# Gain row spread by TensorE, cosine angles ahead of the first norms, masks loaded behind the fifth tile

## The diff under test

The row of gains (`grow`) is loaded to one partition alone, split on VectorE into three bf16 rows whose sum is the float32 row, and spread over the 128 partitions by six matmuls against a row of ones; ScalarE copies the result to `gbc`. The load to 128 partitions is gone. The angles of the cosines are made from the reduced ones of the sines in three steps, not seven, ahead of the first two norms on VectorE, and ScalarE runs all four Sin ahead of the norm of the second tile. The sink logits are loaded earlier, on the semaphore of the positions, and their Exp comes after the second tile's norm. The masks `cbd` are loaded behind the load of the fifth tile of x and the transpose of the third, where before they came behind the load of the fourth tile.

```diff
@@ -214,6 +214,8 @@
         posi = A.place(183808, [128, NT], I32)
         posf = A.place(183872, [128, NT], F32)
         invf = A.place(183936, [128, 32], F32)
+        grow, grest = A.place(192576, [128, D], F32)[0:1], A.place(196672, [128, D], F32)[0:1]
+        g3row = A.place(200768, [128, 3, D], BF16)[0:1]
 
         for k_, n_ in (("cwt", 60), ("alb", 8), ("dtb", 8), ("spx", 256), ("spa", 256), ("g_", 128), ("g3", 192), ("gr", 128), ("gx", 256), ("gxs", 384), ("gtot", 128)):
             A.alloc(k_, [128, n_], F32)
@@ -314,7 +316,7 @@
         d_x = [sem("d_x%d" % i) for i in range(4)]
         d_gm = sem("d_gm")
         d_pos = sem("d_pos")
-        d_snk = sem("d_snk")
+        g_v, g_p = sem("g_v"), sem("g_p")
         d_cw = sem("d_cw")
         d_dn = sem("d_dn")
         d_wo = sem("d_wo")
@@ -328,8 +330,8 @@
         qk_p, qk_v = sem("qk_p"), sem("qk_v")
         ga_mm, ga_a = sem("ga_mm"), sem("ga_a")
         at_k, at_s, at_p, at_o, at_d, at_r, at_e, ao_p, ao_v = (sem("at_" + k) for k in ("k", "s", "p", "o", "d", "r", "e", "tp", "tv"))
-        cv_e, cv_z, cv_dw, cv_mm, cv_x, cv_cm, cv_s, cv_sq, cv_nm, cv_l, cv_n, cv_k, cv_tr, cv_tv = (
-            sem("cv_" + k) for k in ("e", "z", "dw", "mm", "x", "cm", "s", "sq", "nm", "l", "n", "k", "tr", "tv"))
+        cv_z, cv_dw, cv_mm, cv_x, cv_cm, cv_s, cv_sq, cv_nm, cv_l, cv_n, cv_k, cv_tr, cv_tv = (
+            sem("cv_" + k) for k in ("z", "dw", "mm", "x", "cm", "s", "sq", "nm", "l", "n", "k", "tr", "tv"))
         d_sh = [sem("d_sh%d" % i) for i in range(2)]
         dp_v, dp_a, dp_m = sem("dp_v"), sem("dp_a"), sem("dp_m")
         d_gdn, d_cbd, d_scr, d_tab = sem("d_gdn"), sem("d_cbd"), sem("d_scr"), sem("d_tab")
@@ -435,7 +437,7 @@
         def dve_norm(dve, t):
             c = 2 * (t % 8)
             if t == 0:
-                dve.wait_ge(d_gbc, 16)
+                dve.wait_ge(at_k, 1)
             if t == 16:
                 dve.wait_ge(d_gm, 16)
             dve.wait_ge(n_a, 3 * t + 3)
@@ -446,6 +448,11 @@
             dve.scalar_tensor_tensor(out=hbn[t % 3], in0=xbn[t % 4], scalar=small[:, c + 1:c + 2], in1=gbc if t < 16 else gmem, op0=ALU.mult, op1=ALU.mult).then_inc(n_h, 1)
 
         def pe_front(pe):
+            pe.wait_ge(g_v, 5)
+            for i in range(3):
+                for hf in range(2):
+                    ins = pe.matmul(out=bank(4 + hf), lhsT=onesb[0:1, :], rhs=g3row[:, i, CS[hf]], start=i == 0, stop=i == 2)
+            ins.then_inc(g_p, 1)
             for x in FRONT:
                 kind, t, ki = x
                 front_free(pe, x)
@@ -511,17 +518,19 @@
             act.activation(out=Pt[i % 6].rearrange("p g n -> p (g n)"), in_=f_pair("s", a, ki)[:], func=AF.Exp, scale=0.125).then_inc(at_p, 1)
 
         def act_front(act):
-            for t in range(2):
-                act_norm(act, t)
-            act.wait_ge(d_snk, 16)
-            act.activation(out=sink, in_=sink, func=AF.Exp).then_inc(at_k, 1)
+            act_norm(act, 0)
+            act.wait_ge(g_p, 1)
+            act.copy(out=gbc, in_=pbig[2][:]).then_inc(at_k, 1)
             act.wait_ge(r_v, 8)
             act.activation(out=rtab[:, :, 1, 0:32], in_=rr, func=AF.Sin)
-            act.activation(out=rtab[:, :, 1, 32:64], in_=rr, func=AF.Sin, scale=-1.0).then_inc(r_t, 1)
-            act.wait_ge(r_v, 15)
+            act.activation(out=rtab[:, :, 1, 32:64], in_=rr, func=AF.Sin, scale=-1.0)
+            act.wait_ge(r_v, 11)
             for i in range(2):
-                ins = act.activation(out=rtab[:, :, 0, 32 * i:32 * i + 32], in_=rr, func=AF.Sin)
+                ins = act.activation(out=rtab[:, :, 0, 32 * i:32 * i + 32], in_=ang, func=AF.Sin)
             ins.then_inc(r_t, 1)
+            act_norm(act, 1)
+            act.wait_ge(d_pos, 48)
+            act.activation(out=sink, in_=sink, func=AF.Exp).then_inc(at_k, 1)
             for g in range(FB):
                 a = g - S_LAG
                 if g + 2 < NT + 2:
@@ -531,17 +540,35 @@
                         act_exp(act, a, ki)
 
         def dve_front(dve):
-            dve.wait_ge(d_pos, 32)
+            dve.wait_ge(d_gbc, 16)
+            dve.tensor_copy(out=g3row[:, 0], in_=grow).then_inc(g_v, 1)
+            dve.wait_ge(g_v, 1)
+            dve.tensor_tensor(out=grest, in0=grow, in1=g3row[:, 0], op=ALU.subtract).then_inc(g_v, 1)
+            dve.wait_ge(g_v, 2)
+            dve.tensor_copy(out=g3row[:, 1], in_=grest).then_inc(g_v, 1)
+            dve.wait_ge(g_v, 3)
+            dve.tensor_tensor(out=grest, in0=grest, in1=g3row[:, 1], op=ALU.subtract).then_inc(g_v, 1)
+            dve.wait_ge(g_v, 4)
+            dve.tensor_copy(out=g3row[:, 2], in_=grest).then_inc(g_v, 1)
+            dve.wait_ge(d_pos, 48)
             dve.tensor_copy(out=posf, in_=posi).then_inc(r_v, 1)
             dve.wait_ge(r_v, 1)
             dve.tensor_tensor(out=ang, in0=bc(posf.unsqueeze(2), [128, NT, 32]), in1=bc(invf.unsqueeze(1), [128, NT, 32]), op=ALU.mult).then_inc(r_v, 1)
-            dve_angle(dve, 2, False)
-            for t in range(NPT):
+            dve_angle(dve)
+
+            def first(t):
                 dve_norm(dve, t)
                 dve.wait_ge(h_p, t + 1)
                 dve.tensor_copy(out=hT_at(t), in_=f_bank("ht", t, 0)).then_inc(h_v, 1)
-            dve.tensor_scalar(out=ang, in0=ang, scalar1=PI / 2, scalar2=None, op0=ALU.add).then_inc(r_v, 1)
-            dve_angle(dve, 9, True)
+
+            dve.wait_ge(r_v, 8)
+            dve.tensor_scalar(out=kf, in0=rr, scalar1=PI / 2, scalar2=TWO_PI, op0=ALU.is_gt, op1=ALU.mult).then_inc(r_v, 1)
+            dve.wait_ge(r_v, 9)
+            dve.scalar_tensor_tensor(out=ang, in0=rr, scalar=PI / 2, in1=kf, op0=ALU.add, op1=ALU.subtract).then_inc(r_v, 1)
+            dve.wait_ge(r_v, 10)
+            dve.tensor_scalar(out=ang, in0=ang, scalar1=-PI, scalar2=PI, op0=ALU.max, op1=ALU.min).then_inc(r_v, 1)
+            for t in range(NPT):
+                first(t)
             dve.memset(vtokA[:, :, :, 64:65], 1.0)
             for g in range(FB):
                 if 2 <= g < NT:
@@ -549,7 +576,7 @@
                 if tok(g):
                     P = f_pair("a", g, 0)
                     if g == 0:
-                        dve.wait_ge(r_t, 2)
+                        dve.wait_ge(r_t, 1)
                     if g >= 2:
                         dve.wait_ge(a_ad, g - 1)
                     dve.wait_ge(a_mm, g + 1)
@@ -566,7 +593,7 @@
                 if tok(g - V_LAG):
                     t = g - V_LAG
                     if t == 0:
-                        dve.wait_ge(at_k, 1)
+                        dve.wait_ge(at_k, 2)
                     dve.wait_ge(at_o, t + 1)
                     pv = f_pair("v", t, 0)[:].rearrange("p (g n) -> p g n", g=2)[:, :, 0:260].rearrange("p g (j e) -> p g j e", e=65)
                     dn_ = den[t % 2].rearrange("p (g j) -> p g j", g=2)
@@ -602,12 +629,13 @@
 
         def sp_front(sp):
             sp.dma_start(out=xbn[0], in_=x_d[TS[0], :]).then_inc(d_x[0], 16)
+            sp.dma_start(out=grow, in_=gains["g_mix_pre"]).then_inc(d_gbc, 16)
             sp.dma_start(out=posi, in_=pos_d).then_inc(d_pos, 16)
             sp.dma_start(out=invf, in_=cst_c).then_inc(d_pos, 16)
+            sp.dma_start(out=sink, in_=sink_d.partition_broadcast(128)).then_inc(d_pos, 16)
             sp.dma_start(out=cbf, in_=cst_bf).then_inc(d_cst, 16)
-            sp.dma_start(out=gbc, in_=gains["g_mix_pre"].partition_broadcast(128)).then_inc(d_gbc, 16)
             sp.dma_start(out=xbn[1], in_=x_d[TS[1], :]).then_inc(d_x[1], 16)
-            sp.dma_start(out=sink, in_=sink_d.partition_broadcast(128)).then_inc(d_snk, 16)
+
             def turn(u):
                 if u < NPT:
                     return
@@ -623,10 +651,10 @@
                 else:
                     sp.wait_ge(n_h, t - 3)
                 sp.dma_start(out=xbn[t % 4], in_=x_d[TS[t], :] if t < 16 else mem_d[TS[t - 16], :]).then_inc(d_x[t % 4], 16)
-                if t == 3:
-                    sp.dma_start(out=cbd, in_=cst_dn).then_inc(d_cbd, 16)
                 if t >= 4:
                     turn(t - 2)
+                if t == 4:
+                    sp.dma_start(out=cbd, in_=cst_dn).then_inc(d_cbd, 16)
                 if t == 6:
                     sp.dma_start(out=gdnb, in_=gdn_d.partition_broadcast(128)).then_inc(d_gdn, 16)
                     sp.dma_start(out=gmem, in_=gains["g_mem"].partition_broadcast(128)).then_inc(d_gm, 16)
@@ -1414,21 +1442,18 @@
             dve.wait_ge(f_sg, h + 1)
             dve.tensor_tensor(out=aT[(h // 2) % NFF][:, CS[h % 2]], in0=src, in1=sg[h % 2], op=ALU.mult).then_inc(f_at, 1)
 
-        def dve_angle(dve, n, cos):
-
-            dve.wait_ge(r_v, n)
+        def dve_angle(dve):
+            dve.wait_ge(r_v, 2)
             dve.tensor_scalar(out=ai, in0=ang, scalar1=1.0 / TWO_PI, scalar2=None, op0=ALU.mult).then_inc(r_v, 1)
-            dve.wait_ge(r_v, n + 1)
+            dve.wait_ge(r_v, 3)
```

(14 more changed lines are left out.)

## The computation

```python
def _rms_norm(x, gain):                      # x: (8, 2048, 1024) float32
    xf = x.astype(jnp.float32)
    y = xf * lax.rsqrt(jnp.mean(xf * xf, axis=-1, keepdims=True) + EPS)
    return (y * gain.astype(jnp.float32)).astype(x.dtype)

def _rope(x, positions):
    half = x.shape[-1] // 2
    inv_freq = ROPE_THETA ** (-jnp.arange(half, dtype=jnp.float32) / half)
    ang = positions.astype(jnp.float32)[..., None] * inv_freq
    cos = jnp.cos(ang)[:, :, None, :]
    sin = jnp.sin(ang)[:, :, None, :]
    xf = x.astype(jnp.float32)
    x1, x2 = xf[..., :half], xf[..., half:]
    return jnp.concatenate([x1 * cos - x2 * sin, x2 * cos + x1 * sin], axis=-1)
...
h = _rms_norm(x, g_mix_pre[l])
proj = h @ w_in[l]                           # 2832 columns, 784 of them q, k, v and a, b
aq = _rope(aq.reshape(b, s, ATTN_HEADS, ATTN_HEAD_DIM), positions)
ak = _rope(ak.reshape(b, s, ATTN_KV_HEADS, ATTN_HEAD_DIM), positions)
...                                          # then window attention with masks, sink
```

## Baseline

| what | value |
|---|---|
| median of 3 runs | 1254.28 us (1253.43 to 1256.15) |
| profiled execution, its own time | 1256.71 us |
| span of the profiled execution, core 7 (slowest) | 1255.2 us |
| spans of the 8 cores | 1245.5 to 1255.2 us |
| PE busy over the span | 1147.7 us (91%) |
| DVE / ACT / POOL busy | 634.8 (51%) / 615.6 (49%) / 485.9 (39%) us |
| granted TensorE clock, mean of core 7 | 0.975 |
| PE busy, 0 to 20 us / 20 to 34 us / 34 to 50 us | 1.01 / 8.49 / 8.74 us |
| first matmul of the second stage in the chain of waits | 148.85 us |

### One profiled run, no edit

How to read it: one execution, slowest core, us unless ns; L and a number is a source line. 1 busy time by engine, 2 the same in 40 slices (tenths; PEclk the granted TensorE clock), 3 DMA queues, 4 the chain that set the end, 5 groups by cost and what they waited for, 6 DMA issues and landing times.

```text
span 1255.2 us, 23954 instructions; the slowest of 8 cores (1245.5 to 1255.2 us)
## 1 busy us (share of the span) xinstructions
PE 1147.7 (91%) x7959; PEld 618.1 (49%) x7959; DVE 634.8 (51%) x1041; ACT 615.6 (49%) x1267; POOL 485.9 (39%) x416
## 2 busy tenths in 40 slices
PE   2688899999799998886789999999999999999997
PEld 1344445454477776764334444434444444444443
DVE  4676565567488888883557997522121111212111
ACT  3465436666389998884557777741111111111111
POOL 0332325442488889995324554221101220000022
PEclk9899999999799999997899999999999999999999
DMA  7987162431200000007945967777742124442011
GB/s 175 171 153 137 22 116 49 83 69 50 51 3 3 2 3 2 3 2 135 231 78 116 172 111 103 118 133 119 120 84 63 51 67 80 72 84 52 17 51 68
DMA packets 103570, 101.00 MB, mean 80 GB/s; under 512 B 72312, under 2 KB 83844, under 8 KB 103452
## 3 DMA queue, kind: packets, MB, share of 16 engines
q0 software_dynamic: 22896, 45.13, 22.9%
q1 hardware_dynamic: 80556, 54.34, 18.5%
HBM read 112.91 MB, written 8.59 MB: 97 GB/s over the span
## 4 chain that ended last, share of the span: by engine, by line
PE 72%; DMA 7%; POOL 6%; ACT 5%; issue 5%; DVE 4%; SPq 0%; ACTq 0%; DVEq 0%; POOLq 0%
PE pb L732 21%; PE pb L750 11%; PE pb L891 7%; DMA arena<-arena 6%; PE pb L765 4%; PE pb L781 4%; PE pb L799 3%; PE pb L840 3%; PE pb L1054 2%; PE pb L952 2%; PE pb L967 2%; POOL arena L1669 2%; PE pb L1058 2%; DMA arena<-x 1%; POOL arena L1681 1%
## 5 line engine op out<-in xcount | busy, mean ns | idle before, releaser
L732 PE MATMUL pb<-arena 128*128 128x512 bf16 x1216 | 262.8, 379 | 2.4 <-DVE arena L1415 2.4
L732 PEld LDWEIGHTS pb<-arena 128*128 128x128 bf16 x1216 | 118.9, 98 | 146.2 <-issue 2.9
L1415 DVE TENSOR_TENSOR arena<-pb,arena 128x512 bf16<-128x512 f32 x88 | 57.2, 687 | 219.5 <-ACT arena L1157 219.3
L1157 ACT ACTIVATE arena<-pb 128x512 bf16<-128x512 f32 x88 | 48.3, 594 | 218.1 <-PE pb L732 216.7
L750 PE MATMUL pb<-arena 128*128 128x512 bf16 x660 | 142.8, 379 | 0.0
L1272 ACT CAST arena<-pb 128x512 bf16<-128x512 f32 x224 | 124.6, 603 | 17.5 <-PE pb L1058 13.1
L1655 POOL DMA_DIRECT2D arena<-w_gu x40 | 21.5, 537 | 255.3 <-PE pb L732 196.6
L1054 PE MATMUL pb<-arena 128*128 128x128 bf16 x896 | 87.9, 221 | 22.6 <-DVE arena L1521 17.7
L750 PEld LDWEIGHTS pb<-arena 128*128 128x128 bf16 x660 | 64.6, 98 | 77.9
L687 POOL TENSOR_TENSOR arena<-arena 128x1024 f32<-128x1024 f32 (+1 forms) x16 | 36.4, 2275 | 150.7 <-DVE arena L654 144.2
L1521 DVE TENSOR_TENSOR arena<-pb,arena 128x256 bf16<-128x256 f32 x192 | 78.7, 420 | 26.0 <-PE pb L1054 23.8
(11 more groups left out here) (224 smaller groups left out, 2265.4 us busy)
## 6 DMA issues: line engine op xcount, KB each, us to landing
arena<-w_gu POOLq DMA_DIRECT2D x44, 512.0 KB, 6.2
arena<-x SPq DMA_DIRECT2D x32, 512.0 KB, 6.2
out<-arena SPq DMA_DIRECT2D x15, 512.0 KB, 2.6
arena<-arena SPq DMA_DIRECT2D x24, 256.4 KB, 3.8
arena<-w_dn POOLq DMA_DIRECT2D x11, 512.0 KB, 8.4
arena<-w_inr POOLq DMA_DIRECT2D x4, 1024.0 KB, 14.4
arena<-w_ckv POOLq DMA_DIRECT2D x4, 1024.0 KB, 11.4
arena<-w_cqt POOLq DMA_DIRECT2D x1, 2048.0 KB, 30.3
```

Source lines behind the costliest of these rows:

```text
L732: ins = pe.matmul(out=bank(B + 2 * a_ + nn), lhsT=w_[:, c, a_, :], rhs=h3T[:, c, CS[tg * 2 + nn]], start=c == 0, stop=c == 7)
L1415: dve.tensor_tensor(out=aT[(h // 2) % NFF][:, CS[h % 2]], in0=src, in1=sg[h % 2], op=ALU.mult).then_inc(f_at, 1)
```

## Forecast, written ahead of the run

The prediction took the first stage's path to the third tile's transpose, then a row of dependent DMA transposes, as what counts. Start -1.2 plus masks +1.0 gave -0.2 us: 1254.1 us, range 1250.8 to 1257.4.

## Timing with the edit

The kernel needs nearly the same time, 0.42% more.

The changed kernel took 1260.20 us (median of six) against 1254.76 us for the kernel before (median of six): 1.0042 times as long, 95% interval 1.0029 to 1.0055. The ratios leave out executions in which the cores of a die took long at a lower granted clock, here one of 1404.87 us, without which the median is 1260.00 us. In the profiled execution the slowest core is now core 2 with a span of 1258.2 us; over the eight cores the spans rose from a mean of 1250.7 to 1253.3 us.

The account below looks back on a forecast made before the run.

Parts of the forecast that it names:

- a start 1.2 us earlier: First stage: the third tile's DMA transpose, at 33.57 us before, starts about 1.2 us earlier.
- 1.0 us for the masks: Masks' load ahead of the fourth tile's transpose: 3.7 us of transfer, partly absorbed by idle slices, charged 1 us.
- the way to the other side: Masks' whole 3.7 us stay on the row of transposes, start gains nothing: 1258.0 us; slower by over 0.2%: 0.20.
- the time of the first two norms: First stage: first norm starts near 17 us, not 15.75; second near 22.2 us, not 20.3.
- From the second norm to the third: First rotary product barely moves, 29.10 to about 29.2 us; third norm follows directly, without the wait for ScalarE.
- the copies and subtractions of 1024 elements: VectorE, ahead of the first norm: three copies and two subtractions, estimated at 5 us from 0.43 us for 512 elements.
- That the start's gain passes on: The sum of -0.2 us in the first stage passes on through the late transposes, small against 1254 us.
- removing the broadcast: The 512 KB broadcast of the gains goes, for which the first norm waited 2.30 us.

## Review

### Why the prediction was wrong

The forecast was 1254.1 us, 0.2 us less than before; the kernel took 5.4 us more. The terms of the forecast were a start 1.2 us earlier and 1.0 us for the masks.

**The main cause** of the 5.4 us is the new place of the masks' load. Put into the kernel before as the only edit, it made the kernel 1.0032 times as long (1.0017 to 1.0046), which is 4.0 us (2.1 to 5.8), and stretched the time from the issue of the first DMA transpose to that of the fifth (the row, below) from 22.8 to 28.1 us, mean of the cores, with the start unchanged. In the changed kernel with its start restored (the load of the sink logits put back behind the other first loads) the ratio was 1.0052; with the masks put back as well it was 1.0012. All five kernels with the masks late (the changed one, three versions of it and the kernel before with the masks moved) took 1.0032 to 1.0052, though VectorE's norm of the third tile, which releases the first DMA transpose (the third norm, below), began at means from 30.4 to 33.8 us.

**The masks: the mechanism was right, the size was not.** This is the step that failed most. The prediction took 3.7 us of transfer, let idle slices absorb most of it and charged 1 us; the masks moved alone cost about 4 us of the kernel's time. The row grew by 4.3 us in the changed kernel (27.1 against 22.8) and by 5.3 us with the masks moved alone. Idle slices took up only about 1.2 us of the 3.7 in the step of the row where the masks stand: they go out right behind a transpose, and the next transpose follows 2 us later, behind nearly the whole of them (with the masks moved alone, 6.96 us instead of 3.61 to the third issue on core 1). Over the cores that step grew by 2.5 us in the changed kernel, from a mean of 3.5 to 6.0 us, and by 2.4 us with the masks moved alone. The other part is the fourth transpose: from its issue to the fifth the mean went from 10.0 to 12.8 and 13.2 us. It fell behind a 1 MB weight load of GpSimd on four cores instead of one, and took 19.28 us on the slowest core with the masks moved alone. That the weight load is what makes it slow is not shown. With the masks and the start both restored no core issued it behind the weight load, and the same step still took a mean of 12.7 us. The prediction named the masks in the row as the way to the other side, at 1258.0 us, and priced it too low: it added the 3.7 us and nothing for the fourth transpose taking longer.

The Trainium skill, page "DMA: Bandwidth & Descriptors", section "Queues, rings and completion order", says that each DMA engine takes the descriptors of one ring in their order and goes round robin between the queues that have work. The order of the transposes behind the masks on SyncE's queue agrees with the first: with the masks moved alone, they landed on core 1 near 42.2 us and the transpose behind them at 44.56 us. Slow transposes beside GpSimd's weight load would go with the second, but no run here took the weight load away.

**The start: forecast 1.2 us earlier, measured 2.1 us later** (third norm 31.3 to 33.4 us, means). The step that failed is the time of the first two norms. They were forecast 1.25 and 1.9 us later than before and came 3.8 and 5.3 us later (means 15.1 to 18.8 us and 19.6 to 24.9 us). From the second norm to the third the forecast was nearly right: 8.5 us, measured 8.4. The lengths of the operations were right: 0.68 and 1.21 us for the copies and subtractions of 1024 elements, 4.9 us in all, as estimated. What was left out is a landing. The matmuls that spread the gains need the tile of ones, and in the changed kernel that is loaded behind the sink logits, whose load had stood last. VectorE's angles wait for the sink logits too, but with that wait alone removed the third norm came no earlier (33.8 us). The ones came to TensorE at a mean of 14.6 us; with the sink load last it was 13.0 us and the third norm was back at 31.2 us. From the ones on, the work is serial: the matmuls (2.71 us), then on ScalarE the copy, a table load, four sines, the statistics of the second tile and a second table load, and only then the second norm. From the first norm to the second took 6.1 us, forecast 5.2. With ScalarE's part of the second norm ahead of the sines the second and the third norm came 3 us earlier. Each of the two repairs alone brings the third norm back to where it was (31.2 us) or ahead of it (30.4 us), and neither brings the kernel below 1.0034. The Trainium skill, page "ScalarE: Activation LUTs", section "What ACT_TABLE_LOAD costs", gives 1283 ns for a table load, and the trace agrees with 1.28 us. The same page of the Trainium skill adds a drain of about 1380 ns for every switch to a different set; these rows do not show it, and the measurement decides: the copy ends at 19.00 us, the load runs from 19.02 to 20.30 and the first sine starts at 20.31.

**That the start's gain passes on** was the prediction's other assumption, and it holds only for what the row of transposes does not take back. Here the issue of the fifth DMA transpose went from a mean of 55.7 to 61.8 us, 6.1 us later, and the second stage began 3.0 us later. About half was made up: from that issue to the second stage a core took 88.0 to 92.8 us before and 86.4 to 90.2 us after. On the slowest core of each profiled execution (core 7 before, core 2 after) the second stage began 4.5 us later and the span grew by 3.0 us; the 5.4 us of the medians have no such breakdown, as one execution of each kernel was profiled.

**What removing the broadcast gave.** The 512 KB are gone, and the third x load, which waits for the first half of the weights, goes out at a mean of 14.1 us, not 17.0. Nothing on the path waited for that load: on core 2 ScalarE begins the statistics of the third tile at 25.41 us without idling.

**What stays open** is the share of the late start. With the masks back and the start late the kernel took 1.0039 (1.0013 to 1.0065), with both restored 1.0012 (0.9997 to 1.0027). The intervals overlap, and the profile of the first shows the extra time of its slowest core behind the first stage. One time of 1272.59 us, with two cores at a granted clock of 0.96, does much for the 1.0039: the other eight have a median of 1258.6 us, against 1256.4 us with both restored and 1255.9 us for the kernel before on the same chip. The mean start of the second stage says the same: 147.8, 146.4 and 146.2 us. So a late start of about 2 us may cost about 2 us once the masks are out of the way. With the masks late no cost of the late start can be told, as restoring the start left the ratio at 1.0052 or 1.0034.

### What to carry to other kernels

Before moving a load, ask what stands behind it in its queue. With a 672 KB load left in a half-idle stretch (DMA share 0.53) and the start restored, the changed kernel took 1.0012 of the time before; the same load between two dependent transposes cost 0.3% of the kernel, about the 3.7 us estimated for its transfer. Idle slices of the DMA engines took up little of it, because the next link of the chain stood directly behind it in the queue. And when a computation replaces a load, list every small tile that the new computation reads: here the tile of ones, loaded together with the identity that was first needed at 17 us, set the start once it was needed at 10 us.

### What was not expected of the hardware

The sink logits are 32 bytes for each of 128 partitions, 4 KB in all, and took 8.0 to 11.6 us to land; the identity tile of 128 KB behind them took a mean of 11.1 us over the cores, against 9.1 us before and 9.9 us in the changed kernel with the sink load last. Two rows of the list of DMA issues of after, core 2, 0 to 60 us (count, KB each, us to landing):

```profile
arena<-cst_bf SPq DMA_DIRECT2D x1, 128.0 KB, 11.7
...
arena<-sink SPq DMA_DIRECT2D x1, 4.0 KB, 10.1
```

A DMA transpose of one tile took 3.31 us at one place and 19.28 us at another, and its length varied from core to core of one execution: in the kernel before, the fourth issue was followed by the fifth after 8.1 us on core 2 and after 12.9 us on core 1.
